# A decoder stack on one core: a norm's inverse root applied behind the next slab's matmuls instead of ahead of them

## What was changed

The first slab behind each of the four norms takes `x * gain` instead of the normed, shifted h. Since h = x·gain·inv + shift, its product with the weights is (W·(x·gain))·inv + W·shift: the inverse root is applied to the result in PSUM by VectorE, and W·shift is made by 32 more matmuls of two columns each (`shift_products`). While these matmuls run, the sums, the spread and the h for the later slabs are made. Behind the experts ScalarE rounds the first two slabs of layer 0 ahead of the new tiles rather than behind three of four squares, and VectorE, not GpSimd, takes the first slab's remainder. The first of four groups of the feed-forward loop is unrolled. The final norm stays as it was.

```diff
@@ slabs_to_x, TensorE (norms behind w_out and behind the last feed-forward group)
+            slab_starts(pe, m + 2, 0)
+            for k in range(KT):
+                pe.wait_ge(ahead_lo, 8 * (u - 2) + k + 1)
+                slab_piece(pe, 0, k, *raised)
+                if k == 1:
+                    last_sums(pe, u, sq)
+                elif k == 2:
+                    spread_inverse(pe, u)
+                elif k == 5:
+                    shift_products(pe, u - 2)
...
+        def shift_products(pe, e):
+            pe.wait_ge(shift_ready, e + 1)
+            for f in range(2):
+                for k in range(KT):
+                    cols = slice(k * SLAB_COLS + f * P, k * SLAB_COLS + f * P + P)
+                    out = px[1][:, 2 * f:2 * f + 2]
+                    pe.matmul(out, w_hi[0][:, cols], shift_parts[:, k], start=(f == 0 and k == 0), stop=False,
+                              skip_group_check=True)
+                    last = pe.matmul(out, w_lo[0][:, cols], shift_parts[:, k], start=False, stop=(k == KT - 1),
+                                     skip_group_check=True)
+            last.then_inc(shift_done, 1)
+        def raise_scalar(act, tiles, into, gain):
+            for k in tiles:
+                act.activation(into[:, k], xT[:, k], ACT.Identity, scale=gain(k)).then_inc(ahead_hi, 1)
+        def raise_vector(dve, e, tiles, hi, lo, gain):
+            for k in tiles:
+                dve.wait_ge(ahead_hi, 8 * e + k + 1)
+                dve.scalar_tensor_tensor(lo[:, k], xT[:, k], gain(k), hi[:, k].bitcast(F32), ALU.mult,
+                                         ALU.subtract).then_inc(ahead_lo, 1)
...
+        def ahead_product(dve, v, m, e):
+            v(dve.tensor_copy(T[:, 2], px[3][:]))
+            dve.wait_ge(shift_done, e + 1)
+            dve.tensor_reduce(shift_out[:, 0:2], px[1][:, 0:4].rearrange("p (f n) -> p f n", f=2), AX.X, ALU.add)
+            dve.wait_ge(slab_done[0], m + 1)
+            for f in range(2):
+                dve.tensor_tensor(T[:, f], pd[f][:], T[:, 2], ALU.mult).then_inc(ahead_out, 1)
...
@@ behind the experts, TensorE
-            pe.wait_ge(moe_x, 1)
-            norm_tensor(pe, 2, O)
-            spread_inverse(pe, 2)
+            pe.wait_ge(moe_x, 5)
+            slab_starts(pe, LAYERS_AT, 0)
+            for k in range(KT):
+                pe.wait_ge(ahead_lo, k + 1)
+                slab_piece(pe, 0, k, x_hi, x_lo)
+                for n in ((), (), (), (0,), (1,), (2, 3), (), ())[k]:
+                    pe.wait_ge(norm_sq, 4 * 2 + n + 1)
+                    for tile in (2 * n, 2 * n + 1):
+                        last = token_sums(pe, O[:, tile], tile == 0, tile == KT - 1)
+                    if n == 3:
+                        last.then_inc(norm_sum, 1)
+                if k == 6:
+                    spread_inverse(pe, 2)
+                    shift_products(pe, 0)
@@ behind the experts, ScalarE
-            for n in range(3):
-                act.wait_ge(moe_x, 2 * n + 2)
-                norm_squares(act, O, [n])
-            for j in range(2):
-                act.wait_ge(moe_used, MOE_SLABS)
+            act.wait_ge(moe_used, MOE_SLABS)
             for j in range(2):
                 split(act, LAYERS_AT, j)
-            act.wait_ge(moe_x, KT)
-            norm_squares(act, O, [3])
+            for k in range(KT):
+                act.wait_ge(moe_x, k + 1)
+                raise_scalar(act, (k,), x_hi, next_gain)
+                for n in ((), (), (), (0,), (1,), (), (2,), (3,))[k]:
+                    norm_squares(act, O, [n])
             norm_roots(act, 2)
@@ behind the experts, VectorE
+            next_modulation(0)
+            remainder(dve, LAYERS_AT, 0)
             for f in range(KT):
                 dve.wait_ge(back_done, f + 1)
                 dve.tensor_tensor(xT[:, f], banks[f][:], xT[:, f], ALU.add).then_inc(moe_x, 1)
+                for k in ((), (), (), (), (0, 1), (2,), (3,), (4, 5, 6, 7))[f]:
+                    dve.wait_ge(moe_x, k + 1)
+                    raise_vector(dve, 0, (k,), x_hi, x_lo, next_gain)
@@ norm_hi_part, ScalarE: the next slab in buffer 0 is rounded ahead of the last tile of h
+                if k == KT - 1 and slab_behind is not None:
+                    split(act, slab_behind, 0)
```

More of the change, by code:

```diff
@@ L192, in build @@
         norm_val, norm_hi, h_ready = sem("norm_val"), sem("norm_hi"), sem("h_ready")
+        ahead_hi, ahead_lo, ahead_out = sem("ahead_hi"), sem("ahead_lo"), sem("ahead_out")
+        shift_ready, shift_done = sem("shift_ready"), sem("shift_done")
         y_val, y_hi_ready, y_ready = sem("y_val"), sem("y_hi_ready"), sem("y_ready")
@@ L197, in v1, with inner @@
             return vec[rows, V1[name].start + i:V1[name].start + i + 1]
-        def inner(eng, count):
+        def inner(eng, count, first=0):
             eng.sem_inc(loops_begun, 1)
-            return eng.Fori(0, count)
+            return eng.Fori(first, count)
         def split(act, m, j):
@@ L304, in norm_roots, with norm_hi_part @@
             act.activation(T[:, 0, 0:TB], px[0][:, 0:TB], ACT.Sqrt, bias=EPS, scale=1.0 / D).then_inc(norm_root, 1)
-        def norm_hi_part(act, u, sq, shift):
+        def norm_hi_part(act, u, sq, shift, slab_behind=None):
             for k in range(KT):
+                if k == KT - 1 and slab_behind is not None:
+                    split(act, slab_behind, 0)
                 act.wait_ge(norm_val, 8 * u + k + 1)
@@ L347, in norm_add, with slabs_to_x @@
                 dve.wait_ge(norm_added, added - 2 + n)
-        def slabs_to_x(pe, m, hi, lo, ready, u, sq, added):
+        def slabs_to_x(pe, m, hi, lo, ready, u, sq, added, raised=None):
             for n in range(3):
@@ L365, in slabs_to_x, with last_sums @@
                 last.then_inc(slab_done[1] if f else half_done, 1)
+            if raised is None:
+                last_sums(pe, u, sq)
+                return
+            slab_starts(pe, m + 2, 0)
[3 more added lines that the diff above has]
+                if k == 1:
+                    last_sums(pe, u, sq)
+                elif k == 2:
+                    spread_inverse(pe, u)
+                elif k == 5:
+                    shift_products(pe, u - 2)
+        def last_sums(pe, u, sq):
             for k in (0, 1):
@@ L369, in slabs_to_x, with shift_vector, slabs_to_x_scalar @@
             token_sums(pe, sq[:, 7], False, True).then_inc(norm_sum, 1)
-        def slabs_to_x_scalar(act, m, sq, u, rotated=False):
+        def shift_products(pe, e):
[17 more added lines that the diff above has]
+                                         ALU.subtract).then_inc(ahead_lo, 1)
+        def shift_vector(dve, v, e, shift):
+            if e:
+                dve.wait_ge(shift_done, e)
+            v(dve.tensor_copy(shift_parts[:, :, 0], shift))
+            dve.tensor_tensor(shift_parts[:, :, 1], shift, shift_parts[:, :, 0].bitcast(F32),
+                              ALU.subtract).then_inc(shift_ready, 1)
+        def ahead_product(dve, v, m, e):
[5 more added lines that the diff above has]
+                dve.tensor_tensor(T[:, f], pd[f][:], T[:, 2], ALU.mult).then_inc(ahead_out, 1)
+        def slabs_to_x_scalar(act, m, sq, u, rotated=False, raised=None, gain=None):
             for n in range(4):
@@ L377, in slabs_to_x_scalar @@
                     act.wait_ge(slab_out[(n - 1) % 2], m + (n - 1) // 2 + 1)
+                    if raised is not None:
+                        raise_scalar(act, (2 * n - 2, 2 * n - 1), raised, gain)
                     norm_squares(act, sq, [n - 1])
@@ L385, in slabs_to_x_scalar @@
             act.activation(sq[:, 6], xT[:, 6], ACT.Square).then_inc(half_sq, 1)
+            if raised is not None:
+                raise_scalar(act, (6,), raised, gain)
             act.preload_act_table(ACT.Sqrt)
@@ L388, in slabs_to_x_scalar @@
             act.activation(sq[:, 7], xT[:, 7], ACT.Square).then_inc(norm_sq, 1)
-            norm_roots(act, u)
+            if raised is None:
+                norm_roots(act, u)
+            else:
+                raise_scalar(act, (7,), raised, gain)
             act.copy(by_half(w_hi[1], 1), by_half(raw[1], 1)).then_inc(w_hi_ready[1], 1)
+            if raised is not None:
+                norm_roots(act, u)
         def by_half(buffer, f):
@@ L1580, in build @@
         small2 = sb("small2", [P, 72])
+        next_mod = sb("next_mod", [P, 16])
+        shift_parts = sb("shift_parts", [P, KT, 2], F32R)
+        shift_out = sb("shift_out", [P, 2])
         V_tok = V[:].rearrange("p (b a) n -> p b (a n)", b=TB)
@@ L1606, in build @@
         hidT_lo = [over(f"hidT_lo{n}", T, 2 * TOK + 256 * n, [P, 256], F32R)[:] for n in range(2)]
+        x_hi, x_lo = (over(name, base, 0, [P, KT, TOK], F32R) for name, base in (("x_hi", V), ("x_lo", QK)))
         pos_row = T[:, 3]
@@ L1649, in lv_, with next_gain @@
             return lay[:, i:i + 1]
+        def next_gain(k):
+            return next_mod[:, 8 + k:9 + k]
```

(91 more changed lines are left out.)

## The computation

```python
def rms_norm_2(x, gain=None):
    y = xf * lax.rsqrt(jnp.mean(xf * xf, axis=-1, keepdims=True) + EPS)
    ...
for l in range(DEPTH_2):
    mod = c_act @ w_ada[l] + b_ada[l]
    sh1, sc1, gt1, sh2, sc2, gt2 = ...
    h = rms_norm_2(x, norm1[l]) * (1.0 + sc1) + sh1
    proj = h @ w_in[l]
    ...
    x = x + gt1 * (merged @ w_out[l])
    h2 = rms_norm_2(x, norm2[l]) * (1.0 + sc2) + sh2
    hidden = jnp.square(jax.nn.relu(h2 @ w_ff1[l]))
    x = x + gt2 * (hidden @ w_ff2[l])
return rms_norm_2(x, final_norm)
```

## Where the time went without the edit

| | |
|---|---|
| time, median of 3 runs | 2777.82 us (2771.78 to 4490.74) |
| the profiled execution | 2772.3 us, span 2770.5 us |
| PE busy | 2693.5 us (97%) |
| DVE busy | 1492.1 us (54%) |
| ACT busy | 1072.2 us (39%) |
| POOL busy | 906.2 us (33%) |
| mean granted TensorE clock | 0.976 |

### One profiled run, no edit

The page is one execution under the profiler, slowest core; times in us unless marked ns, Lnnn a source line. Parts: engine busy times, 40 slices in busy tenths (PEclk is TensorE's granted clock), DMA queues, the critical chain, the costliest instruction groups (busy, mean ns, idle before and its releaser), DMA issues.

```text
span 2770.5 us, 33644 instructions
## 1 busy us (share of the span) xinstructions
PE 2693.5 (97%) x13510; PEld 2261.1 (82%) x13510; DVE 1492.1 (54%) x1630; ACT 1072.2 (39%) x1242; POOL 906.2 (33%) x209
## 2 busy tenths in 40 slices
PE   7899989999999999999999999999999999999998
PEld 6688678888789888888878888798988888888887
DVE  5764663899772455345363454644393364445435
ACT  3332362778542542334232223324433343323223
POOL 2221002000043244344433444341443444434434
PEclk9899898999989999999999999999999999999999
DMA  7110003799522265223233333221562233233333
GB/s 273 61 46 16 1 22 138 269 368 363 214 88 92 74 245 186 89 93 127 92 104 124 114 122 128 88 92 61 187 256 90 91 114 106 91 129 114 114 125 111
DMA packets 61145, 361.42 MB, mean 130 GB/s; under 512 B 7265, under 2 KB 8161, under 8 KB 25825
## 3 DMA queue, kind: packets, MB, share of 16 engines
q1 hardware_dynamic: 58720, 353.84, 35.7%
q10 hardware_dynamic: 2304, 5.90, 0.6%
HBM read 357.59 MB, written 2.10 MB: 130 GB/s over the span
## 4 chain that ended last, share of the span: by engine, by line
PE 81%; DVE 3%; ACT 1%; issue 1%; ACTq 0%; DVEq 0%
PE pd L266 19%; PE pd L267 19%; PE pd L268 19%; PE pd L287 2%; PE pd L286 2%; PE pd L285 2%; PE pd L1953 2%; PE pd L1955 2%; PE pd L1954 2%; DVE sb_y_lo L1683 2%; PE pd L1980 1%; PE px L323 1%; PE pd L1982 1%; PE pd L1981 1%; PE pd L1910 1%
## 5 line engine op out<-in xcount | busy, mean ns | idle before, releaser
L220 POOL TENSOR_TENSOR sb_w_lo<-sb_raw,sb_w_hi 128x2048 fp32r<-128x2048 f32 x182 | 850.1, 4671 | 1741.5 <-ACT sb_w_hi L211 1741.5
L266 PE MATMUL pd<-sb_h_hi,sb_w_hi 128*128 128x512 f32 x1664 | 662.6, 398 | 14.6 <-DVE sb_h_lo L423 10.0
L267 PE MATMUL pd<-sb_h_lo,sb_w_hi 128*128 128x512 f32 x1664 | 652.3, 392 | 0.0
L268 PE MATMUL pd<-sb_h_hi,sb_w_lo 128*128 128x512 f32 x1664 | 652.0, 392 | 0.0
L211 ACT CAST sb_w_hi<-sb_raw 128x2048 fp32r<-128x2048 f32 x182 | 347.9, 1912 | 391.3 <-PE pd L268 365.7
L266 PEld LDWEIGHTS pd<-sb_h_hi,sb_w_hi 128*128 128x128 f32 x1664 | 315.8, 190 | 85.2 <-issue 18.0
L266 PE MATMUL pd<-sb_y_hi,sb_w_hi 128*128 128x512 f32 x928 | 363.8, 392 | 8.3 <-DVE sb_y_lo L1683 4.2
L267 PEld LDWEIGHTS pd<-sb_h_lo,sb_w_hi 128*128 128x128 f32 x1664 | 316.0, 190 | 66.4 <-issue 2.2
L268 PEld LDWEIGHTS pd<-sb_h_hi,sb_w_lo 128*128 128x128 f32 x1664 | 315.2, 189 | 66.6
L267 PE MATMUL pd<-sb_y_lo,sb_w_hi 128*128 128x512 f32 x928 | 362.1, 390 | 0.0
L268 PE MATMUL pd<-sb_y_hi,sb_w_lo 128*128 128x512 f32 x928 | 361.9, 390 | 0.0
(11 more groups left out here) (541 smaller groups left out, 3869.4 us busy)
## 6 DMA issues: line engine op xcount, KB each, us to landing
sb_raw<-in_slabs SPq DMA_DIRECT2D x190, 1024.0 KB, 4.9
sb_moe_raw<-in_moe SPq DMA_DIRECT2D x56, 1024.0 KB, 6.5
sb_raw<-in_moe SPq DMA_DIRECT2D x28, 1024.0 KB, 6.4
sb_QK<-in_ada SPq DMA_DIRECT2D x32, 512.0 KB, 5.7
sb_V<-in_ada SPq DMA_DIRECT2D x32, 512.0 KB, 5.6
sb_M<-in_ada SPq DMA_DIRECT2D x16, 512.0 KB, 13.9
sb_Y<-in_ada SPq DMA_DIRECT2D x16, 512.0 KB, 5.9
sb_MG<-in_ada SPq DMA_DIRECT2D x16, 512.0 KB, 6.0
```

The lines of the kernel that those rows point to most:

```text
L220: pool.tensor_tensor(w_lo[j][:], raw[j][:], w_hi[j][:].bitcast(F32), ALU.subtract).then_inc(w_lo_ready[j], 1)
L266: pe.matmul(out, w_hi[j][:, cols], hi[:, k], start=(k == 0), stop=False)
L267: pe.matmul(out, w_hi[j][:, cols], lo[:, k], start=False, stop=False)
L268: last = pe.matmul(out, w_lo[j][:, cols], hi[:, k], start=False, stop=(k == KT - 1))
```

## Measured

The kernel now needs 1.0% more time.

The changed kernel takes 2802.82 us (median of 4 runs, 2797.7 to 2803.73) against 2774.8 us before: a ratio of 1.0104, 95% interval 1.0079 to 1.0129. It is slower by about 28 us where 11 us less were forecast. One of the four runs of the kernel before, 4490.74 us, is a slow one and is left out of the ratio. The profiled execution took 2802.64 us, span 2800.8 us.

A forecast was written before the change was run, and what follows sets the result against it. TensorE was taken to set the kernel's end nearly everywhere. Gains of 1.9 us at three norms (5.7) and 5.6 behind the experts made 11 us off an undisturbed 2772: 2762 us predicted, range 2751 to 2775.

The forecast's parts named there:

- narrow matmuls: At each of the four norms, 32 added narrow matmuls at 0.108 us each cost 3.5 us.
- sums and spread: Behind w_out, 2.59 and 1.17 us are kept; behind the experts, 64 sums drop from 0.164 to 0.108 us each.
- idle: TensorE's waits between slabs go, within 6.84 us behind w_out and 15.6 behind the experts; some 0.8 stays behind the experts.
- wide matmuls, by the clock: Full clock after the norm: ten matmuls take 2.3 us, not 4.58, behind w_out; eleven 2.5, not 4.91, behind the experts.
- TensorE bounds the kernel, and only the four places count: TensorE sets the kernel's end nearly everywhere; only what stands between its slabs can be gained, at four places.
- The price of the narrow matmuls: A narrow matmul costs 0.108 us, taken from 2.59/24 for the sums behind w_out; 32 cost 3.5 us a norm.
- Removes the waits and probably the slow clock: Behind w_out, the change ends TensorE's waits between slabs and probably the slow clock after them, another 2.3 us.
- The new work of ScalarE and VectorE has a slab of 10.9 us to hide in: At the norms, added ScalarE and VectorE work fits beside a TensorE slab of 10.9 us.
- the idle step: Behind the experts, the fifth add ends near 761.9 and TensorE waits some 0.8 us for the first new tile.
- The product in PSUM is taken out before the third slab needs the bank: Behind each norm, the first slab's product leaves its PSUM bank before TensorE's third slab needs it; no wait.
- The rival named for "slower", 2790 us,: Narrow matmuls lower the clock, or VectorE returns bank or table late: 5 us lost per norm; no chance of its own.
- Within 2%: The whole kernel's time stays within 2% of before, given a chance of 0.98.

## Afterwards

### Why the prediction was wrong

**The main cause.** The change removed some 12 us of waiting in four places, one at each norm, and put more work and new waits into the same places. Two things did it. First, its 128 matmuls of two columns take 15.7 us of TensorE's time and lower the clock; leaving out 96 of them makes the changed kernel 17 us faster (2785.3 against 2802.8 us, and 13.3 us in the traced stretches around the norms). Second, two VectorE operations that now stand ahead of the add of tile 6 to x hold TensorE up for 2.9 us at three norms; moving only them behind the adds makes it 18 us faster (2784.5 us, and 12.8 us in the stretches). The part of the kernel that is the same in all of them varied by up to 8 us between executions, so the 17 and 18 us are good to some us only. With 96 narrow matmuls left out, the two operations moved, and ScalarE's rounding of the next slab back in its old place, the kernel takes 2764.3 us, 0.3% less than before (ratio 0.997, 0.9956 to 0.9985). So these three account for the whole loss; that kernel is a test and no remedy, as it leaves out part of W·shift.

The forecast can be set against the traces term by term (us over the four places; the clock is that over wide matmuls):

| | forecast | measured |
|---|---|---|
| narrow matmuls | +14.0 | +15.7 |
| sums and spread | -4.5 | -5.8 |
| idle | -11.4 | +4.2 |
| wide matmuls, by the clock | -9.3 | +12.2 |
| sum | -11.2 | +26.3 |

The narrow matmuls make the kernel slower, but their own time was in the forecast. The miss lies in the last two terms, 21.5 us in the clock and 15.6 us in the idle time.

**TensorE bounds the kernel, and only the four places count: held.** 26 of the 30 us between the two traces lie in them. The others came in a part that is the same in both kernels, whose length differs from run to run by about as much.

**The price of the narrow matmuls: about right at full clock.** 3.5 us a norm were forecast, 14.0 in all, from 0.108 us for a one-column matmul; measured were 15.7. The two-column matmuls stand 0.11 us apart at the full clock, as the one-column ones do, and 0.21 at the low one. The Trainium skill, "TensorE: Matmul & The Clock Gate", section "LDWEIGHTS (loading the stationary operand)", gives the number of weight columns over 1.2 as nanoseconds, which for 128 columns is 107; by that figure the trace agrees at full clock, and the price is that of the weight load and not of the columns.

**"Removes the waits and probably the slow clock": failed, and the clock is the larger part of the miss.** The forecast took 2.3 us of slow clock out of each norm. The time at the low clock (a granted clock of 0.5, 1.2 GHz) within the four stretches was 44.4 us before and 47.8 after. Before, 26.9 of it fell on idle time and on the narrow sums; after, 37.4 of it falls on wide matmuls, whose time rose by 12.2 us. It falls behind the 2.9 us gap, and among the narrow matmuls without any gap: with them doubled, the low clock grew to 81.9 us. With no gap and few narrow matmuls at the norms behind w_out it doesn't fall (granted clock 1.00, 55.0 us for the stretch, 59.6 before). The Trainium skill, "TensorE: Matmul & The Clock Gate", section "What's actually happening", says that the low clock is the default state and activity lifts it. The rows are in line with that, and show that narrow matmuls back to back, busy in the records, don't reliably hold the clock here. In the changed kernel it fell while the 32 ran, or right at their end, at all four norms; with 8 of them it fell at none; and with the two operations and the rounding moved it stayed at 1.00 through all 32 at one norm.

**"The new work of ScalarE and VectorE has a slab of 10.9 us to hide in": failed, and this is the idle part of the miss.** It gave the length of a slab and not the order in VectorE's queue. The remainders of tiles 4 and 5 of `x * gain` wait for GpSimd's remainder of a slab, 3.4 us for two operations of 0.75; the add of tile 6 stands behind them, and the sums of tile 6 inside the last slab behind that. Idle time rose from 12.2 to 16.4 us where it was to fall to about 1. Behind the experts the idle step held: TensorE waited 0.75 us for the first new tile, where 0.8 was forecast. The trace before showed what such an operation can cost: of the 80 remainders of its output tiles (L1683, both inputs in SBUF), 44 took 0.68 us with GpSimd idle, and 36 some 4.7 us beside it.

**"The product in PSUM is taken out before the third slab needs the bank": failed in the first layer, by 1.3 us.** VectorE's last tile of h took 4.58 us behind GpSimd, and the product stands behind it; TensorE's third slab waits for ScalarE's addition of the shift, one step further on. Two further gaps, of 2.97 and 2.60 us, came where ScalarE's next rounding stands behind rotary tables that VectorE delivers later. Putting the rounding back alone gave 2795.0 us, an interval that meets that of the changed kernel; the wait for GpSimd then fell on the next SBUF operation of VectorE (3.96 us instead of 0.48).

**The rival named for "slower", 2790 us,** was nearest to what came. Of its two ways, the narrow matmuls did pull the clock down inside the slab, and the late return of a bank or a table is found in the gaps of 1.3, 3.0 and 2.6 us. The largest new wait, 8.7 us ahead of the sums of tile 6, is in neither. The rival had no chance of its own, the range ended at 2775, and its 5 us at each of four norms make 2792. "Within 2%" came true, at +1.0%, but that bears out no step: a gain and a loss both fit in it.

Not settled: when exactly the clock falls. Of two stretches of one execution, with the same matmuls and no idle time, one ran at a granted clock of 1.00 and one at 0.92 (57.7 and 62.4 us). Nor is it measured what the change gives with the two operations and the rounding in their better places and the narrow matmuls made cheaper without leaving any out; with all of them in, it took 2783.6 us, still 0.3% above before.

### What to carry to other kernels

Where work moves into the shadow of a busy engine, walk through each queue in order: an operation that is short on average stands in front of others, and its worst duration in the trace is the one that counts (here 4.5 us for a typical 0.75). Price tiny matmuls by their weight loads, and don't count on the granted clock coming back where waiting is replaced by narrow matmuls. A correction such as W·shift is cheap in columns and dear in weight loads: 32 matmuls for 4 columns of result ate what the overlap brought.

### What the runs showed of the hardware

VectorE operations with both inputs in SBUF, and a scalar operation from SBUF to SBUF, waited for the end of the GpSimd operation that ran beside them: 4.58 us for the h remainder and 3.96 for the scalar operation, 0.75 and 0.48 undisturbed. One that takes an operand from PSUM didn't: the add to x stays at 0.75 us under GpSimd. The Trainium skill, "GPSIMD Engine Reference", section "1. Specifications", says that GpSimd's SBUF interfaces are shared with VectorE, with contention for instructions with two SBUF inputs or in a two-port mode; the rows agree, and show its size here: not a slower rate, but nearly the rest of GpSimd's operation.

Narrow matmuls can slow themselves: doubling them added 0.23 us for each one, twice their price at full clock, and low clock in the four stretches grew from 47.8 to 81.9 us.
